# RWKV-7 stage of a hybrid decoder step: compact 32x32 within-chunk matrices, one inverse per chunk, and three tiles of 128 tokens in flight

## The chip, the cores and the metric

One core of one Trainium2 chip runs the whole program in one launch. The metric is the device time in microseconds (us) of an execution; 3264.97 us is the median of three runs of the kernel before. The engines are TensorE (PE in the profile; its weight loads have a row of their own, PEld), VectorE (DVE), ScalarE (ACT), GpSimd (POOL) and SyncE (SP, which here only issues DMAs). Each has its own queue and works it off in order; they meet by semaphores. TensorE writes PSUM (8 banks of 512 float32 in each of 128 partitions), and VectorE and ScalarE carry results from there to SBUF.

## What is computed

The reference is one inference step of a two-layer decoder on 1040 prompt positions (16 meta tokens and 1024 tokens) and 8 sample sequences of 8 tokens. Each layer has an input projection, an RG-LRU branch, an RWKV-7 branch, latent attention (prompt, then samples from a paged cache), gates, an output projection and a layer norm. Only the RWKV-7 branch is touched. It is, for 4 heads of 64 features:

```python
r, k, v = xr @ wr, xk @ wk, xv @ wv                 # x* = u + (u_prev - u) * mix[i]
decay = exp(-exp(-softplus(-(w0 + tanh(xw @ w1) @ w2)) - 0.5))
a = sigmoid(a0 + (xa @ a1) @ a2)
kk = (k * rk_kk) / norm(k * rk_kk);  k_mod = k * (1 + (a - 1) * rk_ka)
# for every token, state s is 64 x 64 for each head
sa = s @ (-kk)
s  = s * w + sa (outer) (kk * a) + v (outer) k_mod
o  = s @ r
# then: group norm of o for each head, + sum(r * k_mod * rk_rk) * v, times the gate
```

The kernels work it in chunks of 32 tokens. Within a chunk, the effect of the tokens on each other is a strictly lower triangular 32x32 matrix N for each head, and the factor wanted is the inverse of (I - N). It is built as a product of (I + N)(I + N²)(I + N⁴)(I + N⁸) for the parts of N within 16x16 blocks, with a correction for the part E between the two 16x16 blocks. Across chunks the state goes on serially.

## The kernel before

All is float32. A layer of the loop (`nc.Fori(0, DEPTH)`) runs five blocks one behind the other, each with its own semaphores and a barrier behind it: project, rwkv, prompt, sample, output (`BLOCKS`). The change lies in `rwkv_block` and in the constants.

The rwkv block works on 11 tiles of 128 tokens (`RT` = 9 tiles of prompt and 2 of samples), of 4 chunks each. The order of the stages is written out by hand in `RWKV_ORDER` (L547 to L566) as a list of (stage, tile, part), and each engine issues its own part of each stage in this order, so that the list is the order of all the queues. For tile t, the list has the products (`prod`), then the eleven steps of `SOLVE` for both halves of the heads (hf 0 and hf 1, two heads each), and beside each step, from `BESIDE`, pieces of the chunk recurrence of tile t-1 (`read`, `write`), of its output, and of the preparation of tile t+1. Two tiles are in flight, and the `mix` step of tile t+2.

The stages and their lines:

- `mix` (GpSimd, L688 to L693): difference of neighbouring tokens, times five gains, plus the input. Two of its three operations are 128x1280.
- `proj` (PE L731, ACT L940 to L943): r, k and v. `low` (PE L738, ACT L947, L948) and `lora` (PE L745, DVE L1002, ACT L952): the two low-rank paths, with the bias added by VectorE.
- `decay`, `sums` (DVE L1010 to L1017, PE L754 and L758, ACT L958 and L959), `keys_*` (DVE L1022 to L1041, GpSimd L698 to L709): decays, normalised keys, and the operands scaled by the decays.
- `bonus` (DVE L1046, and four operations of 128x64 in L1048). It signals `s_keys`, on which `flip` waits.
- `flip` (PE L768, eight transposes; ACT L964 and DVE L1055 copy them): operands with the features on the partitions.
- `prod` (PE L785, DVE L1060 to L1063): products of all 128 tokens with all 128 tokens, 256 columns wide, for each head; the masks keep the 32x32 blocks on the diagonal. So each matrix is held as 128x128 of which a quarter is used.
- The steps of `SOLVE` (PE L794 to L863, ACT L968 to L976, DVE L1071 to L1088): every product is a full 128x128 matmul, one for each head, and the transposed powers are made by TensorE too.
- `read` and `write` (PE L880, L882, L898, L900; DVE L1095, L1104): the recurrence from chunk to chunk, with matmuls of 64x32 and 32x64 weights and 64 columns.
- `out` (PE L910, L913), `norm` (DVE L1113 to L1123, GpSimd L713), `scale` (DVE L1133), `gate` (PE L921, DVE L1143 or L1148).

`run` shows how each queue is made:

```python
for stage, t, k in RWKV_ORDER:
    if stage in stages:
        stages[stage](t, k)
```

Of the kernel before, what the change touches and what calls it, by code (L numbers as in the profile page):

```python
# [18 lines left out]
ALU = mybir.AluOpType  # L19
# [55 lines left out]
C_ID, C_MD, C_ME, C_MS, C_MI, C_B32, C_ONE, C_GT, C_CAUS = range(9)  # L75
# [9 lines left out]
def constants():  # L85
    c = np.zeros((P, C_N), np.float32)
    i = np.arange(P)[:, None]
    j = np.arange(P)[None, :]
    sq = [i == j,
          (i < j) & (i // 16 == j // 16),  # L90
          (i // 32 == j // 32) & (i // 16 < j // 16),
# [145 lines left out]
def project_block(nc, m):  # L237
# [307 lines left out]
SOLVE = ["turn", "n2", "n2t", "n4", "n4t", "n8", "inv", "y", "ey", "wu", "wt"]  # L545
BESIDE = {
    "turn": [("read", -1, 0)],  # L547
    "n2": [("write", -1, 0), ("lora", 1, 0)],
    "n2t": [("read", -1, 1)],
    "n4": [("write", -1, 1)],  # L550
    "n4t": [("decay", 1, 0), ("read", -1, 2)],
    "n8": [("write", -1, 2), ("sums", 1, 0), ("keys_square", 1, 0)],
    "inv": [("read", -1, 3), ("keys_norm", 1, 0)],
    "y": [("write", -1, 3), ("keys_unit", 1, 0), ("out", -1, 0), ("keys_decay", 1, 0)],
    "ey": [("norm", -1, 0)],
    "wu": [("scale", -1, 0), ("bonus", 1, 0)],
    "wt": [("mix", 2, 0), ("gate", -1, 0), ("flip", 1, 0)]}
FRONT = ["mix", "proj", "low", "lora", "decay", "sums", "keys_square", "keys_norm", "keys_unit", "keys_decay", "bonus", "flip"]
RWKV_ORDER = [(f, 0, 0) for f in FRONT] + [("mix", 1, 0)]
for _t in range(RT + 1):  # L560
    _steps = [("prod", 0, 0), ("proj", 1, 0), ("prod", 0, 1), ("low", 1, 0)]
    for _s in SOLVE:
        _steps += [(_s, 0, 0), (_s, 0, 1)] + BESIDE[_s]
    RWKV_ORDER += [(_s, _t + _d, _k) for _s, _d, _k in _steps if 0 <= _t + _d < RT]

def rwkv_block(nc, m):
# [5 lines left out]

    sem, layer, const = m.sem, m.layer, m.const
    s_ld = sem("s_ld2")
    s_mix = sem("s_mix")
# [6 lines left out]
    s_ex = sem("s_ex")  # L584
    s_sg = sem("s_sg")
    s_cum = sem("s_cum")
    s_p = sem("s_p2")
    s_ss = sem("s_ss")
    s_rn = sem("s_rn")
    s_km = sem("s_km")  # L590
    s_pk = sem("s_pk")
    s_keys = sem("s_keys")
    s_fl = sem("s_fl")
    s_fla = sem("s_fla")
    s_flv = sem("s_flv")
    s_prod = sem("s_prod")
    s_prode = sem("s_prode")
    s_pe = {k: sem("s_pe_" + k) for k in SOLVE}
    s_ev = {k: sem("s_ev_" + k) for k in SOLVE}
    s_z0 = sem("s_z0")  # L600
# [4 lines left out]
    s_o2 = sem("s_o2")  # L605
    s_var = sem("s_var2")
    s_cen = sem("s_cen")
    s_gr = sem("s_gr")
    s_on = sem("s_on")
# [3 lines left out]
    s_pool = sem("s_pool2")  # L613
    s_sto = sem("s_sto2")
    (rkw, w1, w2, prow, s_in, s_out, s_run, du, xm, tw, r_sb, k_sb, v_sb, wa, sg, logd, dec, kk, sq, ss, bb, km,
     rk, sc4, nkt, bt, kt, rt, bh, kh, bonus, fm, pc, ndt, nd, net, akt, n2, n2t, n4, n4t, n8, z, y, ey, wu, qm,
     akv, wt, u, ob, stats, mv, on) = carve(
        m.work, (2, 3, WA), (2, 2 * LORA), (2, WA), (7, WA), (NB, 2, HD), (1 + NB, 2, HD), (2, 2, HD), (2, P),
        (5, 2, P), (2, P), (WA,), (WA,), (3, WA), (2 * WA,), (WA,), (WA,), (4, WA), (WA,), (WA,), (4, 4),
        (WA,), (WA,), (WA,), (2, 4), (2, WA), (WA,), (WA,), (WA,), (3, WA), (3, WA), (3, WA), (2, 2, 4 * P),  # L620
        (3, 2, P // CH), *([(2, 2, P)] * 9), (2, 4, 2 * P), *([(2, 2, P)] * 3), (2, 2, 4 * P), (2, 2, HD), (2, P),
        (2, P), (WA,), (4, 6), (4, 4), (WA,))
    ident = const[:, 0:P]
    LOGD = 0.5 * float(np.exp(-0.5))

    def sqc(n):
        return const[:, n * P:(n + 1) * P]

    def halves(x):

        return x.rearrange("p (o n) -> p o n", o=1).to_broadcast([P, 2, P])
# [1395 lines left out]
```

## Time and profile before

| | us |
|---|---|
| median of 3 runs | 3264.97 (3263.72 to 3268.33) |
| the profiled execution, its own time | 3273.61 |
| its span, from first to last instruction | 3271.9 |
| rwkv block, layer 0: from 332.82 to 850.89 | 518.07 |
| rwkv block, layer 1: from 1950.53 to 2467.60 | 517.07 |
| PE busy over the span | 2721.1 (83%) |
| DVE, ACT, POOL busy over the span | 1485.3, 609.9, 449.0 |
| mean granted TensorE clock | 0.850 |

The block's ends are the memset of L1153 and the first copy of the prompt block (L1445). In the rows, times are us from the start of the span. A busy PE is one that has a matmul in its pipe, and says nothing of its pace.
### The profile page before, as it was taken

The page shows a single profiled execution, that of the slowest core. Times are in us where ns is not written, and L with a number is a line of the kernel's source. Part 1 is how long each engine was busy: PE and PEld are TensorE (multiplying, and loading weights), DVE is VectorE, ACT ScalarE, POOL GpSimd, SP SyncE. Part 2 cuts the span into 40 slices and gives each one's busy share as a digit, 9 for nine tenths or more (in the row PEclk, how much of TensorE's full clock was granted, in tenths as well). Part 3 has the DMA queues.
Part 4 walks back from the last instruction along what each step waited for, and adds up shares of the span by engine and source line. Part 5 has one row for each costly group of instructions (what it writes and reads, how often), then busy time and mean ns, then how long its engine had stood idle before and what let it go on. Part 6 is the DMA issues. An engine that isn't in the chain of part 4 may idle for free. (4 is left out here: it accounts for less than half of the span.)

```text
span 3271.9 us, 44984 instructions
## 1 busy us (share of the span) xinstructions
PE 2721.1 (83%) x18372; PEld 1832.9 (56%) x18372; DVE 1485.3 (45%) x3599; ACT 609.9 (19%) x1658; POOL 449.0 (14%) x425
## 2 busy tenths in 40 slices
PE   5899588778788887998988986777887888889988
PEld 3556466666555555664444655666664556556644
DVE  1220366665355654553323104666654545645523
ACT  0210122221222221120012102222212222211200
POOL 0000322222000002220201002222210000032112
PEclk9999788887787777888998997888887777778989
DMA  5020000000100004442121100000001000144331
GB/s 171 33 49 0 29 1 1 1 1 1 40 1 1 1 14 167 175 146 104 68 83 33 17 29 0 1 1 1 1 1 40 1 1 1 30 183 174 116 116 59
DMA packets 50798, 154.70 MB, mean 47 GB/s; under 512 B 15104, under 2 KB 19456, under 8 KB 41408
## 3 DMA queue, kind: packets, MB, share of 16 engines
q1 hardware_dynamic: 38304, 76.30, 7.5%
q0 software_dynamic: 12288, 75.51, 6.2%
q8 instruction: 148, 2.42, 0.3%
q14 instruction: 58, 0.48, 0.0%
HBM read 134.21 MB, written 17.38 MB: 46 GB/s over the span
## 5 line engine op out<-in xcount | busy, mean ns | idle before, releaser
L363 PE MATMUL psum<-work 128*128 128x368 f32 (+1 forms) x1632 | 513.6, 477 | 41.9 <-DMA work<-w_z 41.9
L363 PEld LDWEIGHTS psum<-work 128*128 128x128 f32 (+1 forms) x1632 | 308.7, 189 | 246.6 <-DMA work<-w_z 42.1
L1268 PE MATMUL psum<-work 96*128 96x512 f32 (+5 forms) x480 | 232.8, 616 | 53.8 <-DVE work L1454 45.1
L1862 PE MATMUL psum<-work,mixed 128*128 128x512 f32 (+1 forms) x576 | 255.7, 603 | 19.8 <-DMA work<-w_out 19.8
L1296 PEld LDWEIGHTS psum<-work 128*128 128x128 f32 (+2 forms) x1440 | 197.4, 206 | 105.3 <-issue 54.3
L1296 PE MATMUL psum<-work 128*128 128x64 f32 (+2 forms) x1440 | 208.8, 305 | 45.2 <-DVE work L1329 45.1
L1559 POOL DMA_INDIRECT work<-cache_ckv,pages x64 | 60.9, 951 | 1064.5 <-SPq L1544 830.3
L1429 ACT ACTIVATE work<-psum,work 128x512 f32<-128x512 f32 (+5 forms) x240 | 135.8, 568 | 381.0 <-DVE work L1313 381.0
L1862 PEld LDWEIGHTS psum<-work,mixed 128*128 128x128 f32 (+1 forms) x576 | 107.9, 189 | 156.2 <-issue 136.0
L1610 PE MATMUL psum<-work,ub 32*64 32x256 f32 x2048 | 145.7, 448 | 28.6 <-issue 23.7
L1268 PEld LDWEIGHTS psum<-work 96*128 96x128 f32 (+1 forms) x480 | 90.9, 223 | 126.6 <-issue 79.2
L1736 DVE STREAM_TRANSPOSE work<-work 128x1024 f32<-128x1024 f32 x128 | 150.4, 1213 | 12.6 <-DMA work<-cache_kr,pages 12.6
L976 ACT COPY work<-psum 128x256 f32<-128x256 f32 (+1 forms) x264 | 93.7, 355 | 299.3 <-PE psum L794 117.5
L1282 PE MATMUL psum<-const_sb,work 128*128 128x128 f32 (+1 forms) x720 | 121.0, 302 | 8.8 <-ACT work L1429 8.7
L731 PE MATMUL psum<-work 128*128 128x256 f32 x264 | 98.2, 546 | 34.0 <-POOL work L693 34.0
L1746 DVE TENSOR_REDUCE work<-psum 128x1 f32<-128x1024 f32 x32 | 39.2, 1225 | 191.6 <-PE psum L1610 191.6
L1309 DVE TENSOR_REDUCE work<-psum 128x1 f32<-128x512 f32 (+5 forms) x240 | 122.9, 544 | 4.9
L1610 PEld LDWEIGHTS psum<-work,ub 32*64 32x64 f32 x2048 | 67.0, 150 | 92.6 <-issue 86.9
L1639 PE MATMUL psum<-work,ckv 128*64 128x256 f32 x1024 | 117.6, 382 | 0.7 <-ACT ckv L1698 0.7
L1329 DVE COPY work<-psum 128x512 f32<-128x512 f32 (+5 forms) x240 | 108.6, 480 | 6.4 <-PE psum L1282 4.9
L1908 DVE SCALAR_TENSOR_TENSOR work<-work,psum 128x512 f32<-128x512 f32 (+1 forms) x36 | 23.1, 683 | 192.2 <-PE psum L1862 192.2
L731 PEld LDWEIGHTS psum<-work 128*128 128x128 f32 x264 | 73.2, 287 | 63.8 <-issue 48.2
(256 smaller groups left out, 4378.4 us busy)
## 6 DMA issues: line engine op xcount, KB each, us to landing
work<-w_z SPq DMA_DIRECT2D x4, 2560.0 KB, 10.4
work<-w_out SPq DMA_DIRECT2D x4, 2048.0 KB, 11.5
work<-xres SPq DMA_DIRECT2D x16, 512.0 KB, 4.2
xres<-work SPq DMA_DIRECT2D x16, 512.0 KB, 2.9
xres<-x_tok SPq DMA_DIRECT2D x1, 4416.0 KB, 18.0
work<-xT SPq DMA_DIRECT2D x1, 4416.0 KB, 28.9
work<-w_z SPq DMA_DIRECT2D x2, 2048.0 KB, 9.1
o_ckv<-ckv SPq DMA_DIRECT2D x2, 1104.0 KB, 10.3
```

Of the source, the lines that this page charges most:

```text
L363: last = nc.tensor.matmul(zb[i % 2][n][rows, 0:G], w_ring[:, g % 2, k, lo:lo + Z_W[i]], xT[:, k, span(n)], start=k == 0, stop=k == DK - 1)
L731: last = nc.tensor.matmul(bank[6 + i // 2][:, (i % 2) * WA:(i % 2 + 1) * WA], xm[:, x, k, :], rkw[:, k, i, :], start=k == 0, stop=k == 1)
L1268: last = nc.tensor.matmul(score_bank(i, b)[0:n, 0:w], qt[0:96, h % 2, lo:lo + n], kt[0:96, h % 2, a:a + w], start=True, stop=True)
L1282: last = nc.tensor.transpose(m.bank[4 + (at + g) % 2][0:w, (c % 4) * P:(c % 4) * P + n], pr[0:n, i % 2, c * P:c * P + w], ident[0:n, 0:n])
L1296: last = nc.tensor.matmul(out, pT[0:w, i % 2, c * P:c * P + n], val[0:w, c, h * VD:(h + 1) * VD], start=c == 0, stop=c == t)
L1309: last = nc.vector.tensor_reduce(sm[0:n, b:b + 1], score_bank(i, b)[0:n, 0:w], AX, ALU.max)
L1329: nc.vector.tensor_copy(dst[0:w, :, 0:n], src[0:w, :, 0:n]).then_inc(s_pte, 1)
L1429: last = nc.scalar.activation(pr[0:n, i % 2, a:a + w], score_bank(i, b)[0:n, 0:w], ACT.Exp, bias=mx[0:n, i % 2:i % 2 + 1], scale=SCALE, ac ...
L1610: last = nc.tensor.matmul(m.bank[a][64 * s:64 * s + 64, 0:KEYS * CH], m.qrep[half][r, c // 2, (c % 2) * H_C * NS + b * NS:(c % 2) * H_C * ...
L1639: last = nc.tensor.matmul(m.bank[6 + n % 2][64 * s:64 * s + 64, 0:R], pT[:, n % 2, j, 64 * s:64 * s + 64], pgc[:, n % RING, s, j * R:(j + ...
L1736: last = nc.vector.transpose(kt[:, half, s], pgc[:, n % RING, s, :].rearrange("p (j k n) -> p j k n", j=KEYS, k=2) [:, :, half, :])
L1862: last = nc.tensor.matmul(yb[t % 2][half][0:n, :], m.mixed[:, k, lo:lo + n], wo[:, k, half * 512:half * 512 + 512], start=k == 0, stop=k = ...
```

## The change

It rewrites the order and nearly all stages of the block. What it computes stays the same.

- **Compact matrices.** `prod` multiplies only the four 32x32 blocks on the diagonal, by 32 matmuls of 64x32 weights and 64 columns in place of 8 of 64x128 and 256 columns. The four matrices of each head (N, and three others) stand side by side in one buffer `X` of 128x512 for each tile of tokens (chunk and row on the partitions; head, matrix and column along them; two deep), made by one masked multiply of 128x512; E is a second one of 128x128.
- **Products of 32x32 blocks.** `small` multiplies them: 16 matmuls of 32x32 weights and 32 columns, one for each head and chunk, each in its own 32x32 part of TensorE's array, all into one PSUM bank. All copies and sums of the solve are 128x128. The transposed powers are made by VectorE's 32x32 transpose.
- **One inverse.** The correction by E is folded into the factor (`mid`, `zf`), and the factor is applied once (`wu`), in place of `y`, `ey` and `wu`. `SOLVE` has 9 steps, for all heads at once.
- **Three tiles in flight.** `norm`, `centre`, `finish` and `gate` work on tile t-2. Nearly all buffers that this needs are two or three deep. The order has RT+2 rounds.
- **Work moved.** `mix` goes from GpSimd to VectorE, with 3 of its 5 outputs; the other two are folded into the weights of `low` (`wl`, once a layer). The products of GpSimd's `keys_decay` go to VectorE. The LoRA bias becomes a 33rd row of the weights, and ScalarE reads PSUM directly. ScalarE gets both copies of `flip`, the squares of the keys (4 with a sum, `accum_out`), the bonus (4 of 128x64), the copy of the output, and the centring (4 of 128x64). GpSimd keeps two `pow` of 128x4. One small DMA (a row of `prow`) is added, and `w1` is loaded ahead of `rk_w`.

The core of the diff:

```diff
-SOLVE = ["turn", "n2", "n2t", "n4", "n4t", "n8", "inv", "y", "ey", "wu", "wt"]
+SOLVE = ["prod", "n2", "z1", "z2", "z3", "mid", "zf", "wu", "wt"]
+BESIDE = {
+    "prod": [("low", 1, 0), ("read", -1, 0), ("norm", -2, 0)],
+    "n2": [("proj", 1, 0), ("lora", 1, 0), ("write", -1, 0)],
+    "z1": [("read", -1, 1), ("decay", 1, 0), ("centre", -2, 0)],
+    "z2": [("write", -1, 1), ("sums", 1, 0), ("finish", -2, 0)],
+    "z3": [("read", -1, 2), ("keys_norm", 1, 0), ("gate", -2, 0)],
+    "mid": [("write", -1, 2), ("unit", 1, 0)],
+    "zf": [("read", -1, 3), ("keys_decay", 1, 0)],
+    "wu": [("write", -1, 3), ("flip", 1, 0), ("out", -1, 0)],
+    "wt": [("bonus", 1, 0), ("mix", 2, 0)]}
...
+            def prod(t, _):
+                pe.wait_ge(s_fle, 2 * t + 2)
+                for hf in range(2):
+                    for i in range(2):
+                        for c in range(C4):
+                            for p in range(2):
+                                f = fm[64 * p:64 * p + 64, t % 2, hf]
+                                at = hf * P + i * 2 * CH
+                                last = nc.tensor.matmul(
+                                    bank[2 + p][rows(c), at:at + 2 * CH],
+                                    f[:, (2 + i) * P + CH * c:(2 + i) * P + CH * (c + 1)],
+                                    f[:, 0:2 * P].rearrange("p (e n) -> p e n", e=2)[:, :, rows(c)],
+                                    start=True, stop=True)
+                last.then_inc(s_pe["prod"], 1)
+            def small(t, bank_, lhs, rhs):
+                for g in range(H_B):
+                    for c in range(C4):
+                        last = nc.tensor.matmul(bank_[rows(c), g * CH:(g + 1) * CH], lhs[rows(c), g, 0:CH],
+                                                rhs[rows(c), g, 0:CH], start=True, stop=True)
+                return last
...
+            def z1(t, _):
+                pe.wait_ge(s_turn["n2"], t + 1)
+                pe.wait_ge(s_pow["n2"], t + 1)
+                small(t, bank[5], n2t, n2).then_inc(s_pe["z1"], 1)
+                pe.wait_ge(s_x, 3 * t + 3)
+                pe.wait_ge(s_akv, t + 1)
+                small(t, bank[6], n2, z[:, 0]).then_inc(s_pe["z1"], 1)
...
+            def wus(t, _):
+                pe.wait_ge(s_z, 4 * t + 4)
+                for hf in range(2):
                     for p in range(2):
+                        for c in range(C4):
+                            last = nc.tensor.matmul(out[rows(c), hf, :, p, :], z[rows(c), 4, 2 * p + hf, :],
+                                                    na[rows(c), t % 2, :, head(hf, p)], start=True, stop=True)
...
             def out(t, _):
                 for hf in range(2):
+                    for i in range(2):
+                        for p in range(2):
+                            for c in range(C4):
+                                x = u[rows(c), hf, p * HD:(p + 1) * HD] if i == 0 else \
+                                    v_sb[rows(c), t % 3, head(hf, p)]
+                                last = nc.tensor.matmul(bank[p][rows(c), P + hf * HD:P + (hf + 1) * HD],
+                                                        X[rows(c), t % 2, 2 * p + hf, (2 * i + 1) * CH:(2 * i + 2) * CH],
+                                                        x, start=False, stop=i == 1, skip_group_check=True)
...
+            def mix(t, _):
+                link(nc.vector.tensor_tensor(du, prev, now, ALU.subtract))
+                for j, i in enumerate((0, 2, 3)):
+                    for k in range(2):
+                        last = nc.vector.scalar_tensor_tensor(xm[:, j, k, :], du[:, k, :], gain(i, k), now[:, k, :],
+                                                              ALU.mult, ALU.add)
...
+                nc.vector.transpose(flat(nd), X[:, t % 2, :, 0:CH]).then_inc(s_x, 1)
+                nc.vector.tensor_tensor(z[:, 0], X[:, t % 2, :, 0:CH], four(ident_c), ALU.add).then_inc(s_x, 1)
```

In one round the new order gives TensorE: `prod` 32 matmuls, `low` 4, `n2` 16 and 16 (the second with 64 columns), `proj` 6 of 256 columns, `lora` 2 of 256, `z1` and `z2` twice 16 each, `sums` 3 of 256 columns and 2 of 4, `z3`, `mid` and `zf` 16 each, `wu` 16 of 128 columns, `flip` 8 transposes, `out` 32, `wt` and `gate` 2 transposes each, and `read` and `write` 8 for each of 4 chunks, as before.

## Rows read from the trace of the kernel before

**Rows 1.** Windows of stretches of layer 0's block: front, nine tiles, end

```profile
core 0: us, PE busy (x) PEld busy (x) DVE busy (x) ACT busy (x) POOL busy (x), PEclk, DMA share, GB/s
332.82:373.27 40.45, 11.46 (x35) 8.48 (x35) 12.01 (x20) 4.62 (x12) 15.81 (x12) 0.55 0.15 59
410.54:583.46 172.92, 137.98 (x1224) 113.22 (x1224) 109.85 (x292) 37.05 (x112) 45.94 (x40) 0.86 0.00 1
583.46:795.02 211.56, 171.55 (x1530) 140.84 (x1530) 133.71 (x366) 46.31 (x140) 51.94 (x47) 0.86 0.00 1
831.50:850.89 19.39, 12.73 (x146) 10.71 (x146) 7.08 (x32) 0.00 (x0) 1.01 (x1) 0.51 0.08 32
```

**Rows 2.** Windows within one tile, from one flip to the next

```profile
583.46:588.12 4.66, 3.98 (x17) 2.77 (x17) 0.97 (x2) 0.59 (x1) 0.00 (x0) 0.50 0.00 0
588.12:591.60 3.48, 3.48 (x14) 2.69 (x12) 1.69 (x4) 0.00 (x0) 0.00 (x0) 0.79 0.00 0
...
603.60:616.90 13.30, 12.80 (x143) 11.55 (x141) 9.67 (x27) 3.51 (x11) 3.50 (x4) 1.00 0.01 1
616.90:625.70 8.80, 1.45 (x5) 0.56 (x4) 8.70 (x24) 0.53 (x2) 7.98 (x7) 0.69 0.00 1
```

**Rows 3.** Timeline of that tile's last 6 us: start, us, engine line, what

```profile
619.79 3.04 DVE L1133 SCALAR_TENSOR_TENSOR work<-work 128x64 f32<-128x64 f32 x4
...
622.64 2.51 POOL L693 TENSOR_TENSOR work<-work,ub 128x1280 f32<-128x1280 f32 x1
...
623.20 2.62 DVE L1048 SCALAR_TENSOR_TENSOR work<-work 128x64 f32<-128x64 f32 x4
...
625.87 1.97 PE L768 MATMUL psum<-const_sb,work 128*128 128x128 f32 x8 [2.29 <-DVE work L1048]
```

**Rows 4.** Chain that ended last: 32 records of 512 columns at full clock

```profile
3158.22 13.73 PE psum L1862 x32
```

**Rows 5.** Timeline, a write of one chunk at clock 1.00, and its successor

```profile
815.85 0.34 PE L898 MATMUL psum<-work 32*64 32x64 f32 x4
...
816.25 0.33 PE L900 MATMUL psum<-work 32*64 32x64 f32 x4
816.51 0.44 PE L818 MATMUL psum<-const_sb,work 128*128 128x128 f32 x2
```

**Rows 6.** Timeline, a read of one chunk at clock 0.50

```profile
833.85 0.43 PE L880 MATMUL psum<-work 64*32 64x64 f32 x4
...
834.49 0.43 PE L882 MATMUL psum<-work 64*32 64x64 f32 x4
```

**Rows 7.** Groups by form: busy, mean ns, for DVE and ACT operations

```profile
L1063 DVE TENSOR_TENSOR work<-psum,const_sb 128x512 f32<-128x512 f32 x44 | 30.0, 681 | 0.0
L1305 DVE TENSOR_TENSOR psum<-psum,const_sb 128x128 f32<-128x128 f32 x128 | 38.3, 299 | 55.9 <-PE psum L1268 53.8
L1017 DVE TENSOR_TENSOR work<-work 128x256 f32<-128x256 f32 x22 | 9.2, 418 | 0.0
L1104 DVE SCALAR_TENSOR_TENSOR work<-work,psum 128x64 f32<-128x64 f32 x176 | 41.6, 278 | 101.9 <-PE psum L900 101.9
L1705 ACT COPY cq<-psum 128x64 f32<-128x64 f32 x32 | 4.5, 226 | 51.8 <-PE psum L1630 51.8
L1429 ACT ACTIVATION_READ_ACCUMULATOR work<-psum,work 128x1 f32 x192 | 37.4, 195 | 0.0
L969 ACT COPY work<-psum 128x128 f32<-128x128 f32 x44 | 11.9, 271 | 0.0
L1736 DVE STREAM_TRANSPOSE work<-work 128x1024 f32<-128x1024 f32 x128 | 150.4, 1213 | 12.6 <-DMA work<-cache_kr,pages 12.6
```

**Rows 8.** Windows in the last tile's solve: PE always busy, clock low

```profile
806.00:809.00 3.00, 3.00 (x26) 2.71 (x26) 0.52 (x2) 0.54 (x2) 0.00 (x0) 0.50 0.03 5
...
812.00:815.00 3.00, 3.00 (x27) 2.60 (x27) 1.63 (x5) 0.00 (x0) 0.00 (x0) 0.53 0.00 0
```

**Rows 9.** Timeline, GpSimd's first operation of the block, behind the weights' DMAs

```profile
342.30 0.61 POOL L688 TENSOR_TENSOR work<-ub 128x256 f32<-128x256 f32 x1 [127.87 <-DMA work<-swkv]
```

More of the change, by code:

```diff
@@ L854, in wus @@
[L854 to L863 removed]
+                    last.then_inc(s_fl, 1)
@@ new lines, in bonus_, with take, stage @@
+            def bonus_(t, _):
+                act.wait_ge(s_bon, t + 1)
+                if t >= 3:
+                    act.wait_ge(s_on, t - 2)
+                for h in range(H_B):
+                    last = nc.scalar.activation(heads(bv[:, t % 3])[:, h], heads(v_sb[:, t % 3])[:, h], ACT.Copy,
+                                                scale=sc4[:, h:h + 1])
+                last.then_inc(s_bv, 1)
+            def take(name, after, to, done):
+                def stage(t, _):
+                    act.wait_ge(s_pe[name], after(t))
+                    nc.scalar.copy(flat(to), bank[5][:, 0:P]).then_inc(done, 1)
+                return stage
@@ new lines, in centre @@
+            def centre(t, _):
+                act.wait_ge(s_nb, t + 1)
+                if t >= 1:
+                    act.wait_ge(s_on, t)
+                for h in range(H_B):
+                    last = nc.scalar.activation(heads(xh)[:, h], heads(ob)[:, h], ACT.Identity, scale=mv[:, h, 3:4],
+                                                bias=nb[:, h:h + 1])
+                last.then_inc(s_xh, 1)
+            act.wait_ge(s_ld, N_LD)
+            run({"low": low, "proj": proj, "lora": lora, "sums": sums, "flip": flip, "bonus": bonus_, "n2": squares,
+                 "z1": take("z1", first_of_two, n4, s_pow["n4"]), "z2": take("z2", first_of_two, n8, s_pow["n8"]),
+                 "mid": take("mid", lambda t: t + 1, mid, s_mid), "wu": wus, "wt": wts, "out": out, "centre": centre})
@@ L1161 @@
+            last.then_inc(s_fold, 1)
+            dve.wait_ge(s_gnt, 1)
+            nc.vector.tensor_copy(gnb, bank[4][:, 0:2 * P:P])
+            run({"mix": mix, "decay": decay, "keys_norm": keys_norm, "unit": unit, "keys_decay": keys_decay,
+                 "bonus": bonus_, "prod": prod, "n2": squares, "z1": z1, "z2": z2, "z3": z3, "zf": zf, "read": read,
+                 "write": write, "norm": norm, "centre": centre, "finish": finish, "gate": gate})
 Q_TILES = [(t * P, min(P, TP - t * P)) for t in range(RT_P)]
```

624 lines of the change are left out of this document (296 added, 328 removed).

## The prediction

> **What bounds the kernel now.** I read the windows over the rwkv block first, then those within one tile, then the timeline at that tile's end. A tile runs from one `flip` to the next. Four tiles lie between 410.54 and 583.46 and five between 583.46 and 795.02 [rows 1], so a tile takes 384.5 / 9 = 42.7 us. In these nine tiles PE is busy 80% at a mean clock of 0.86, VectorE 63%, ScalarE 22%, GpSimd 25% (of which two `mix` operations of 2.4 to 2.5 us are half). Within a tile there are two parts [rows 2]. For 33.4 us, to 616.90, PE hardly rests. Then come 8.8 us in which it works 1.45 us, and VectorE 8.70. There, four 128x64 operations of VectorE (L1133) take 3.04 us and four others (L1048) 2.62 us while GpSimd's `mix` runs beside them, and the next `flip` waits for L1048 [rows 3]; such operations take 0.28 us undisturbed (L1104) [rows 7]. The idle stretch costs twice, for after it the clock is 0.50 for some 8 us [rows 2]. So the block is bound by PE for three quarters of a tile and by a chain through VectorE and GpSimd for the rest.
>
> **What the change does to PE.** Prices at full clock first. 32 records of 512 columns take 13.73 us [rows 4], 0.429 each, so 0.213 for 256 columns and 0.107 for 128; a full-width weight load holds narrower matmuls at about 0.11 too. A `write` of a chunk is 8 matmuls, 16 records; the fourth of its four groups starts 0.40 us after the first, and the operation behind it 0.66 us after the first [rows 5]: 16 x 0.027 = 0.43 and a change-over of about 0.2. At clock 0.50 a `read`'s groups lie 0.213 us apart [rows 6], 0.053 a record.
>
> Before, one tile has 22 records of 256 columns (4.7 us), about 156 wide ones at 0.107 (16.7) and 128 small ones at 0.027 (3.5): 24.9 us. That this took 33.4 is the low clock of the first 8 us (some 4 us) and about 0.1 us for each of some 45 hand-overs. The method holds, so I use it on the new order.
>
> After, per round:
> - Wide: `proj` 12 x 0.213 = 2.6; `lora` 4 x 0.213 = 0.85; `sums` 6 x 0.213 + 4 x 0.107 = 1.7; `low` 8 x 0.107 = 0.85; 12 transposes at 0.107 = 1.3. Together 7.3 us, against 21.4 before.
> - Small: `prod` 32 matmuls, eight `small` products of 16 = 128, the value product 16, `wu` 16, `out` 32, `read` and `write` 64. That is 288 matmuls, 576 records. **This is the unknown price**: no row shows 32x32 weights with 32 columns. Nearest is a record of 64 columns, 0.027 [rows 5], the upper bound if fewer columns don't cost more. If four blocks of the array really work at once, 32 columns need 27 / 4 = 7 ns: the lower bound. I take 0.027, since every record must still be issued: 15.6 us.
> - 27 groups of one shape, each with a change-over of 0.1 to 0.2 us [rows 5]; I take 0.15: 4.0 us.
> - Stalls: `z3`, `mid`, `zf`, `wu`, `flip` follow each other through one copy (0.27, L969) or one sum of VectorE (0.30, L1305) [rows 7] and have only a `read` or `write` of 0.43 between them. I count 0.3 us each: 1.5 us.
>
> Sum 28.4 us at full clock. `proj` can follow 4 us of small matmuls, at whose end the clock may be low; for that I add a tenth, **P = 31 us a round** where now it is 42.7.
>
> A rule speaks against the packing. The Trainium skill, "TensorEngine Tiling (Array Packing)", Instruction Overhead, says that each matmul has about 60 cycles of overhead, so that a dimension already small shouldn't give the tiling factor; at 2.4 GHz that is an estimated 25 ns a record and would make the 15.6 us 14.4. It excludes the 7 ns, and the trace agrees in so far as no record comes faster than 27 ns.
>
> **What it does to the other engines.** VectorE, per round: 3 operations of 512 columns at 0.68, 13 of 256 at 0.42, two of `decay` 0.65 together, 14 of 128 at 0.30, 4 transposes (1.21 for 1024 columns, so 0.15 to 0.30; I take 0.25), reads and writes 4 x 0.42 and 8 x 0.28, `norm` and trifles 1.7 [rows 7]: 2.0 + 5.5 + 0.65 + 4.2 + 1.0 + 3.9 + 1.7 = 19 us, where it has 27. That `mix` (2.2 of it) comes onto VectorE costs nothing while 12 us of slack stand beside it; it stands last in the round, one tile ahead of its use. ScalarE: 2.4 for four passes of 512, 3.8 for those of 256, 1.1 for four of 128 (L969), 0.5 for `low`, 12 of 64 columns at 0.23 (L1705) and four reads of the sum at 0.195 (L1429): 11 us [rows 7]. One place where it might be late: `centre` waits for VectorE's `nb` ahead of the copy of N⁸, on which `z3` waits; `sums` (1.7 us of PE) covers it. GpSimd keeps 2 us, and with it goes what slowed L1048 and L1133. The added DMA is small beside the weights, which land 9.5 us into the block [rows 9]; `w1` first or not changes nothing, since PE waits for all six.
>
> **The block.** The first `flip` comes 40.45 us into it [rows 1], `prod` some 2.6 us later. Of these 43 us go about 5.5 (`mix` on GpSimd, now done while the weights load), 5 (the disturbed bonus) and 2.5 (GpSimd's products): 30 us. Then 11 rounds, the first 5 us lighter (no reads of a tile before); then the last tile's four chunks and its norm, 19.4 us now [rows 1], 20 with the longer way over ScalarE. Together 45 + 11 P, against 518. Both layers alike: time = 3265 - 2 x (518 - 45 - 11 P) = 2319 + 22 P. The profiled execution took 3273.6 for a span of 3271.9, 8.6 more than the median; taken from its own time it is 3010, and by the median 3001. **P = 31 gives 3001 us.**
>
> **Rivals.**
> 1. *The clock stays low for much of a round.* For: in the last tile PE was busy without a break from 806 to 815, with 128-column work and two chunks' small matmuls, and the clock stayed at 0.50 [rows 8]; and the new rounds have still less wide work, 7.3 us in 31. Against: it rose each time during `prod` and `proj` [rows 2], `proj` is kept, and the idle stretch ahead of which it fell goes. If wide work and reads and writes double, but the issue of the others doesn't: 14.6 + 6.8 + 448 x 0.027 + 5.5 = 39 us, 3177; half of this effect 34 to 35 us, 3075. Chance 0.25.
> 2. *Blocks that write one bank queue up.* All four blocks of `small`, of the value product and of `wu` write one bank. Then each takes its columns alone: `small` 16 x 2 x 0.027, as in the sum; the value product 32 x 0.053 = 1.7 for 0.86; `wu` 32 x 0.107 = 3.4 for 0.86. P = 34.4, 3076 us. Two row groups in different banks do overlap in `read`; on one bank no row shows it. Chance 0.08. The Trainium skill, the same page, "Gotcha 1: PSUM Pressure", says that row tiles cannot access one bank at the same time; no run so far shows it.
> 3. *A new wait between engines takes PE's place*, at the narrow chain of `mid` to `flip` or at a buffer too few: 4 us a round, P = 35, 3089. The queues are in order, and one late ScalarE copy holds all behind it; but PE has work of other tiles in between. Chance 0.07.
> 4. *Slower.* The clock stays low throughout, and the small record goes with the clock as the reads' did, 0.053 [rows 6]. Then 14.6 + 576 x 0.053 + 5.5 = 50.6 us, 3432. It decides from P = 43, where 2319 + 22 P passes 3265: at a low clock all along, from about 0.040 a small record. Against it stand the same facts as against the first. Chance 0.08.
>
> **How the numbers follow.** My forecast, P from 28 to 33, has 0.52: 2935 to 3045. The rivals have 0.25, 0.08, 0.07 and 0.08. The range is 2920 to 3170: below, small records at 22 ns with few stalls (P = 27.3); above, the first rival nearly whole. It leaves out the fourth and a little on either side. A measurement of this kernel tells about 0.2%, 6.5 us, from no change; "same" would need P within 0.3 us of 43, so 0.02. Faster 0.90, slower 0.08.
>
> **What would show it.** A window between two flips of some 31 us with PE busy above 90% and VectorE near 60%; a `small` product of 32 records in 0.85 us; `flip` idle before it under 1 us; POOL under 3 us a round; a granted clock above 0.85. A clock below 0.7 speaks for the first rival, with `small` at 1.7 us a product for the fourth; `wu` above 3 us for the second; PE idle more than 5 us a round for the third. Blocks outside rwkv should take what they take now; if not, the formula is wrong too.

## The result, and the profile after

The changed kernel takes 2847.02 us (median of 8 runs, 2838.87 to 2860.68) where the kernel before takes 3264.34 on the same chip (8 runs): a ratio of 0.8724, 95% interval 0.8704 to 0.8745. That is 417 us faster where I had forecast 264, and below my range of 2920 to 3170. The profiled execution took 2848.68 us for a span of 2847.0.

Windows over layer 0's rwkv block: front, five rounds, two single rounds, three rounds, end (they answer to [rows 1, 2]; columns as there).

```profile
334.94:358.88 23.94, 9.19 (x36) 6.91 (x37) 7.51 (x30) 5.76 (x20) 1.14 (x1) 0.71 0.27 99
358.88:474.55 115.67, 106.41 (x2849) 87.58 (x2849) 74.91 (x254) 48.46 (x174) 8.87 (x8) 0.84 0.02 4
474.55:499.08 24.53, 21.97 (x625) 18.16 (x623) 16.18 (x59) 10.60 (x37) 2.18 (x2) 0.91 0.01 3
499.08:522.02 22.94, 20.15 (x622) 16.60 (x622) 16.58 (x60) 10.46 (x37) 2.17 (x2) 1.00 0.02 4
522.02:601.00 78.98, 73.06 (x2054) 60.37 (x2055) 53.56 (x188) 34.08 (x119) 6.54 (x6) 0.87 0.02 4
601.00:636.76 35.76, 24.57 (x686) 19.79 (x672) 15.89 (x74) 7.29 (x21) 3.03 (x3) 0.65 0.05 20
```

The `flip` of the second tile starts at 379.45 and that of the eleventh at 594.56: nine rounds in 215.1 us, 23.9 us each. I had 31. A round that is at full clock throughout takes 22.94. PE is busy 88% of it, VectorE 72%, ScalarE 46%, GpSimd 9%. The whole block takes 301.8 us (334.94 to 636.76); my formula 45 + 11 P gives 308 with P = 23.9, and layer 1's block takes 306.0 (1741.09 to 2047.10). So the formula held within 2%, and P was wrong. Outside the two blocks nothing moved that matters, 2239 us where there were 2237: the costliest projection of another block (1632 matmuls) is busy 513.6 us in the trace of before and 515.1 in that of after, and the last one (576 matmuls) 255.7 and 256.0.

The timeline of TensorE in the round at full clock, cut to the parts where terms of my sum can be read:

```profile
499.08 1.09 PE L754 MATMUL psum<-const_sb,work 128*128 128x128 f32 x8
500.10 1.10 PE L888 MATMUL psum<-work 32*32 32x64 f32 x64
...
501.50 0.86 PE L766 MATMUL psum<-work 64*32 64x64 f32 x64
502.28 1.09 PE L713 MATMUL psum<-ub,work 128*64 128x128 f32 x8
503.30 0.31 PE L854 MATMUL psum<-work 64*32 64x64 f32 x4
...
504.49 0.45 PE L777 MATMUL psum<-work 32*32 32x32 f32 x32 [0.53 <-DVE work L1112]
504.76 0.66 PE L790 MATMUL psum<-work 32*32 32x64 f32 x32
505.36 2.86 PE L724 MATMUL psum<-work 128*128 128x256 f32 x12
508.14 1.13 PE L731 MATMUL psum<-work 33*128 33x256 f32 x4
...
509.86 0.75 PE L777 MATMUL psum<-work 32*32 32x32 f32 x64
510.54 0.31 PE L854 MATMUL psum<-work 64*32 64x64 f32 x4
...
511.13 0.70 PE L777 MATMUL psum<-work 32*32 32x32 f32 x59
512.82 0.25 PE L777 MATMUL psum<-work 32*32 32x32 f32 x5 [0.99 <-issue]
...
519.17 0.31 PE L854 MATMUL psum<-work 64*32 64x64 f32 x4 [0.82 <-DVE work L1160]
...
520.17 1.08 PE L831 MATMUL psum<-work 32*32 32x128 f32 x32 [0.33 <-DVE work L1122]
...
522.02 1.09 PE L754 MATMUL psum<-const_sb,work 128*128 128x128 f32 x8
```

Matmuls overlap and their ends are modelled, so a price is read from one start to the next. Two `small` products (L777, 64 records) start at 509.86 and the read behind them at 510.54: 0.68 us, **10.6 ns a record**, the change-over included, where I had taken 27. One product and its follower are 0.27 us apart (504.49, 504.76): 8.4 ns. The lone products `z3` and `mid`, 32 records between a transpose or a read and a write, take 0.38 and 0.40 with their change-over, 12 ns. `prod` (L766) takes 0.78 for 64 records, 12 ns; the value product (L790) 0.60 for 32, 19 ns; `out` (L888) 1.03 for 64, 16 ns; `wu` with its 128 columns (L831) 1.00 for 32, 31 ns.

### The profile page after: what moved, and what is told of

Its sections match the earlier page's. It is cut to its first block and busy times, and to the rows that moved or that the text cites. A ratio compares the mean times of both kernels' runs of the same rounds, so it can differ in the third digit from the quotient of the medians.

```text
span 2847.0 us, 58782 instructions
## 1 busy us (share of the span) xinstructions
PE 2448.8 (86%) x25328; PEld 1610.4 (57%) x25328; DVE 1256.3 (44%) x3309; ACT 636.6 (22%) x1856; POOL 244.8 (9%) x249
## 5 line engine op out<-in xcount | busy, mean ns | idle before, releaser
L364 PE MATMUL psum<-work 128*128 128x368 f32 (+1 forms) x1632 | 515.1, 478 | 40.9 <-DMA work<-w_z 40.9
L1923 PE MATMUL psum<-work,mixed 128*128 128x512 f32 (+1 forms) x576 | 256.0, 604 | 20.8 <-DMA work<-w_out 20.8
L1343 PEld LDWEIGHTS psum<-const_sb,work 128*128 128x128 f32 (+1 forms) x720 | 93.7, 174 | 23.3 <-ACT work L1490 20.3
L1671 PE MATMUL psum<-work 32*64 32x256 f32 x2048 | 101.4, 508 | 0.0
L1700 PEld LDWEIGHTS psum<-work,ckv 128*64 128x64 f32 x1024 | 71.6, 137 | 43.3 <-issue 11.8
```

Of the source, the lines that this page charges most:

```text
L364: last = nc.tensor.matmul(zb[i % 2][n][rows, 0:G], w_ring[:, g % 2, k, lo:lo + Z_W[i]], xT[:, k, span(n)], start=k == 0, stop=k == DK - 1)
L1343: last = nc.tensor.transpose(m.bank[4 + (at + g) % 2][0:w, (c % 4) * P:(c % 4) * P + n], pr[0:n, i % 2, c * P:c * P + w], ident[0:n, 0:n])
L1671: last = nc.tensor.matmul(m.bank[a][64 * s:64 * s + 64, 0:KEYS * CH], m.qrep[half][r, c // 2, (c % 2) * H_C * NS + b * NS:(c % 2) * H_C * ...
L1700: last = nc.tensor.matmul(m.bank[6 + n % 2][64 * s:64 * s + 64, 0:R], pT[:, n % 2, j, 64 * s:64 * s + 64], pgc[:, n % RING, s, j * R:(j + ...
L1923: last = nc.tensor.matmul(yb[t % 2][half][0:n, :], m.mixed[:, k, lo:lo + n], wo[:, k, half * 512:half * 512 + 512], start=k == 0, stop=k = ...
```

## The experiments

All ratios are to the kernel before on the same chip; the kernel after stands at 0.8724. Differences in us are those of the medians; the kernel before took 3264 to 3272 us beside them, so that up to 8 us of a difference can be the chip's (the ratios alone give 126 us where the block order below shows 134). A kernel's mean round is taken from the first transpose of its first `flip` in layer 0 to the last transpose of its last one, over ten rounds: 23.7 us for the kernel after (358.9 to 596.1).

### Does a record cost 10.6 ns? Each product twice

```
-                for g in range(H_B):
+                for g in [g for _ in range(2) for g in range(H_B)]:
```

> Nothing is left out: each of the eight `small` products is issued twice, 256 more records of 32 columns a round, 22 rounds. Theory A (what the profile of after shows: a record on the diagonal blocks costs 10.6 ns at clock 1.00, because the four blocks work at once): 256 x 0.0106 = 2.7 us a round, 60 us in all, some 66 with the low-clock stretches, 2.1 to 2.4%. Theory B (the floor of the prediction, 27 ns of issue for a record, the cheapness in the profile being an artefact of modelled ends): 6.9 us a round, 152 us, 5.3%. Theory C (products are hidden behind VectorE): under 20 us.

Measured: 2963.71 us, ratio 0.9082 (0.9044 to 0.9120), 117 us more than after. Neither number fits by itself: the trace shows two prices. A product and its repetition, and the next pair:

```profile
511.88 1.35 PE L777 MATMUL psum<-work 32*32 32x32 f32 x128
513.16 0.31 PE L854 MATMUL psum<-work 64*32 64x64 f32 x4
...
513.75 0.89 PE L777 MATMUL psum<-work 32*32 32x32 f32 x81
515.93 0.61 PE L777 MATMUL psum<-work 32*32 32x32 f32 x47 [1.29 <-issue]
```

128 records in 1.28 us are 10.0 ns each, as theory A has it. But then, in the middle of a product, TensorE stands still for 1.29 us with nothing that it waits for ("issue"). In the stretch from 384 to 600 such gaps ahead of L777 sum to 18.8 us in 15 places, against 2.3 us in 2 for the kernel after. So half of the surplus of 5.3 us a round is records at 10 ns, as theory A has them, and most of the rest is gaps of another kind, which neither theory had; they are taken up below.

### Why is it cheap? The second pass in one block

The second pass of each product was put into the block of chunk 0:

```
+                for g in range(H_B):
+                    for c in range(C4):
+                        last = nc.tensor.matmul(bank_[rows(0), g * CH:(g + 1) * CH], lhs[rows(0), g, 0:CH],
+                                                rhs[rows(0), g, 0:CH], start=True, stop=True)
```

> Nothing is left out: as the doubled kernel, but the second pass of each product issues all its 32 records in the one block of chunk 0 (operands and outputs on partitions 0 to 31). Theory A (four blocks at once are the reason of the 10.6 ns): a record there takes 27 to 42 ns, 256 of them 6.9 to 10.9 us a round, 152 to 240 us more than the kernel after. Rival (the 10.6 ns is the rate of issue, and where the records lie does not matter): 2.7 us a round, about 60 us more, as the doubled kernel with diagonal records.

Measured: 3135.09 us, ratio 0.9593 (0.9558 to 0.9628): 288 us more than after, 171 more than with the pass on the diagonal. At full clock the trace has the two passes side by side (L777 the diagonal one, L781 the one in a single block):

```profile
508.16 0.45 PE L777 MATMUL psum<-work 32*32 32x32 f32 x32
508.44 1.14 PE L781 MATMUL psum<-work 32*32 32x32 f32 x31
509.39 0.25 PE L794 MATMUL psum<-work 32*32 32x64 f32 x3
509.42 0.19 PE L781 MATMUL psum<-work 32*32 32x32 f32 x1
```

The first 32 records take 0.28 us, the 31 of the second pass 0.98 (508.44 to 509.42): 8.8 against 31.6 ns. Same instruction, same shape, same number: that is 3.6 times. Theory A held, and the rival did not. But the place is not all that differs. In the single block the four matmuls of a head also write the same columns of PSUM one after the other, and what that costs is in the 31.6 and was not measured apart; the next run, with the place alone changed, has 22.5 ns.

The total went over the 240 us of theory A's upper end. 256 records at 31.6 ns are 8.1 us a round, of the 13.1 that a round gets longer; over the whole run the granted clock is 0.814 against 0.861 for after. The gaps of the run before did not come, though the records are as many: from 384 to 600 TensorE waits for "issue" once.

```profile
PE psum L781 <- issue: 0.7, 1, 0.7
```

### The same records, another order

```
-                for g in range(H_B):
-                    for c in range(C4):
+                for c in range(C4):
+                    for g in range(H_B):
```

> Nothing is left out: `small` loops over the chunks outside and the heads inside, so that eight records in a row lie in the same block before the next block is taken. Theory A (neighbouring records overlap because they lie in different blocks): the products lose most of the overlap, 256 records a round at 27 to 42 ns in place of 10.6: 4 to 8 us a round, 90 to 176 us slower. Rival (rate of issue alone): the same time within 0.2%.

Measured: 2980.79 us, ratio 0.9109 (0.9093 to 0.9124), 134 us slower than after, inside theory A's 90 to 176, though by another sum than its 27 to 42 ns a record. This edit adds no instruction and writes nothing twice; it only puts eight records in a row into one block, where after has two, those of one matmul, before the next block. From its timeline, at full clock:

```profile
489.00 1.51 PE L777 MATMUL psum<-work 32*32 32x32 f32 x64
490.44 0.31 PE L854 MATMUL psum<-work 64*32 64x64 f32 x4
```

64 records in 1.44 us, 22.5 ns, where after has 0.68 us. Three of its rounds in the windows:

```profile
478.29:508.30 30.01, 29.96 (x625) 25.49 (x622) 16.83 (x60) 10.52 (x38) 2.17 (x2) 0.72 0.01 3
508.30:539.77 31.47, 31.47 (x624) 26.92 (x622) 16.83 (x59) 10.47 (x37) 2.17 (x2) 0.67 0.01 2
539.77:567.18 27.41, 27.32 (x626) 23.38 (x623) 16.51 (x60) 10.46 (x38) 2.18 (x2) 0.81 0.01 3
```

The mean is 29.6 us. The price alone explains half of it: 256 x 12 ns = 3.0 us of the 6.1 that a round gets longer. The rest goes with the clock, 0.67 to 0.81 in these rounds, though PE never rests in them; that it is the clock's doing is what is left of the sum, not a measurement. That the kernel comes near my forecast round and time (31 and 3001) is in part chance: only these 256 of my 576 records got dear.

### Is it the rows or the columns of the array?

```
-                    ... lhs[rows(c), g, 0:CH],
-                                                rhs[rows(c), g, 0:CH], ...
+                    ... lhs[rows(0), g, 0:CH],
+                                                rhs[rows(0), g, 0:CH], ...
```

> What is changed in the computation: the products of `small` for chunks 1 to 3 are computed from chunk 0's operands (partitions 0 to 31), and land where they belong; so the number and size of all instructions is that of the kernel after, and four neighbouring records share their row block but lie in four column blocks. If distinct column blocks are enough for the overlap: the same time within 0.3%. If records that share a row block queue up: 256 records at 27 to 42 ns in place of 10.6, 4 to 8 us a round, 90 to 176 us slower.

Measured: 2885.59 us, ratio 0.8823 (0.8808 to 0.8838), 1.1% above after. The pair of products stands in its timeline as

```profile
517.04 0.75 PE L777 MATMUL psum<-work 32*32 32x32 f32 x64
517.73 0.31 PE L854 MATMUL psum<-work 64*32 64x64 f32 x4
```

0.69 us for 64 records, as in after. Records that read the same 32 partitions but write four different column blocks overlap as well as diagonal ones; distinct output blocks are enough. The 1.1% miss the 0.3% that I had asked for, and are far from the 90 us of records that queue up. They are not in the records; the clock of the run was 0.842 for 0.861, and why I can't say. The converse, four row blocks into one column block of one bank, was not tried, since their writes to the same partitions and bank would race.

### The gaps called issue: each product four times

> Nothing is left out: each product of `small` is issued four times (768 more records a round, all on the diagonal blocks). The doubled kernel cost 117 us more, 5.3 us a round, where its own records take 8.7 ns each in bursts; 2.1 us a round of it were gaps called issue, in the middle of products. Theory A (TensorE's program is brought in by the instruction queue in packets of 16 KB, and behind a hundred or two of such short records it is not there yet): the gaps grow much more than the bursts, at least 10 us of issue gaps a round, the round at least 16 us longer, 350 us more in all, records in bursts still at 8.7 to 10.6 ns. Rival (the gaps come from something else, one or two a round): 768 x 0.0106 + 2 = 10 us a round, 220 us more.

Measured: 3317.44 us, ratio 1.0168 (1.0148 to 1.0188): 470 us more than after, 21.3 us a round. From 410 to 584, less than four of its rounds of 44.9 us, the waits of TensorE are

```profile
PE psum L777 <- issue: 32.1, 22, 2.5
PE psum L857 <- issue: 2.0, 1, 2.0
PE psum L854 <- issue: 1.6, 1, 1.6
```

with 2.3 more at L875, L873 and L766: 38.0 us in 174, 9.8 a round, just under the 10 that theory A asked as the least. Its other two numbers held (16 us a round and 350 in all). A burst of 128 records took 1.22 us at full clock (515.59 to 516.81), 9.5 ns each, but 1.9 us where the clock was low. The timeline shows how the gaps are spaced:

```profile
499.54 1.16 PE L777 MATMUL psum<-work 32*32 32x32 f32 x113 [1.56 <-issue]
...
503.27 0.31 PE L857 MATMUL psum<-work 64*32 64x64 f32 x1 [2.01 <-issue]
503.51 1.92 PE L777 MATMUL psum<-work 32*32 32x32 f32 x126
507.37 1.93 PE L777 MATMUL psum<-work 32*32 32x32 f32 x128 [1.94 <-issue]
511.10 0.26 PE L777 MATMUL psum<-work 32*32 32x32 f32 x2 [1.80 <-issue]
```

From the gap at 499.54 to the one at 503.27 there are 113 records and 15 of a read, from there to the gap at 507.37 1 and 126, and to the one at 511.10 128: a gap every 127 or 128.

And the queues' view of a window of 33 us of this kernel, then of one round of the kernel after:

```profile
q8 instruction: 9, 0.15, 2.0%
```

```profile
q8 instruction: 5, 0.08, 1.6%
```

The first number is packets, the second MB: 16 KB each. A round of after executes 622 matmul records and as many weight loads on PE; 1244 instructions in five packets, 80 KB, are some 64 bytes each, so a packet carries 128 records, which is the number between the gaps. Longer stretches bear this out. From 384 to 600 the doubled kernel has 6534 records and 51 packets (6534 / 128 = 51.0), the one with the second pass in one block 5063 and 40 (39.6), the block-order kernel 4409 and 35 (34.4).

The times fit as well. In this kernel narrow windows of the DMA view place packets at 497.4, 500.7, 504.5, 508.5, 517.4 and 520.8, and the gaps end at 499.54, 503.27, 507.37, 511.10, 519.72 and 523.38: each 2.1 to 2.9 us behind a packet, and these are all the gaps from 496 to 524. While the gaps follow each other, a packet comes about 1.1 us behind the end of a gap, and the next gap ends some 2.6 later. That is 3.7 to 4.1 us for every 128 records, where the fast order needs 1.1 to 1.4; 128 records of 128 columns would take 128 x 0.107 = 13.7 us.

The rival, that 256 more records a round bring gaps whatever their pace, is met by the kernel with the second pass in one block: as many records as in the doubled kernel, half of its products' at 31.6 ns, and 0.7 us of issue gaps in 216 where the doubled kernel has 18.8 at L777 alone. That TensorE outruns its program is thus shown by counts and times that agree, though not by an edit of the fetch itself.

For the kernel after the gaps are small (4.0 us in nine rounds at L777 and L873), but they bound how far this road goes. Averaged over a round, the 768 records cost 27.7 ns each (21.3 us): 10 ns of burst, 12 of gaps (9.4 us more than in after), and the rest goes with a lower clock, 0.73 from 410 to 584. Where gap follows gap it is 29 to 32 ns (3.73 to 4.10 us for 127 or 128).

### The part that came off GpSimd, alone and undone

In the kernel before, `mix` alone was moved to VectorE; in the kernel after, it alone was moved back:

> Nothing is left out: the kernel before, with one part of the change alone: `mix` moved from GpSimd to VectorE (one subtraction and ten SCALAR_TENSOR_TENSOR of 128x128 a tile; VectorE is in order, and gets about 3 us more of work a tile). Theory A (the stall behind GpSimd's chain at the end of a tile in the kernel before, rows 2 and 3 of the prediction, is worth up to 8.8 us of TensorE idle time a tile, of which the tile's own chain of inverses gives back the most): 3 to 5 us a tile, 22 tiles, 66 to 110 us faster. Rival (the idle time is in the dependent chain of the inverse, and mix is hidden): within 0.5%.

> Nothing is left out: the kernel after, with `mix` back on GpSimd, as a chain of four operations on whole tiles with gains spread by stride (VectorE loses 3 us a round). Theory A (TensorE bounds the round at over 85% busy, and three tiles in flight leave each side engine a round of slack): within 0.7% of after. Rival (the chain on GpSimd slows VectorE by its port, as it did in the kernel before: L1048 three times as long beside it): 1 to 3 us a round slower, 22 to 66 us.

Measured: alone 3199.65 us, ratio 0.9803 (0.9778 to 0.9829), 67 us faster, at the low end of theory A's total. But a tile gained less than its 3 to 5 us: over the ten tiles from the first `flip` to the last it went from 42.3 to 39.7 us (373.3 to 796.6, and 365.8 to 762.7). Some 15 us more come from the front of the two blocks, where the first `flip` starts 7.5 us earlier. `flip` waits 0.80 at most tiles where it waited 2.29 [rows 3]. Undone in the kernel after: 2878.33, ratio 0.8820 (0.8796 to 0.8843), 31 us slower: theory A said 0.7% at most, it is 1.1%, and the rival holds. The groups by form of the two traces, for one operation of `keys_decay`, L1084 in after and L1096 with `mix` on GpSimd:

```profile
L1084 DVE TENSOR_TENSOR work<-work 128x256 f32<-128x256 f32 x9 | 3.8, 419 | 0.0
```

```profile
L1096 DVE TENSOR_TENSOR work<-work 128x256 f32<-128x256 f32 x8 | 14.2, 1771 | 0.0
L722 POOL TENSOR_TENSOR work<-work,ub 128x768 f32<-128x768 f32 x8 | 12.9, 1614 | 0.6
```

It takes 1.77 us for 0.42 while GpSimd's L722 runs beside it (456.10 and 455.98), two others take 0.72 and 0.75 beside shorter operations, and `flip` waits for VectorE 7.0 us in 216 where after has no such wait. So the move is worth 31 to 67 us of the 417. The compact products with the one inverse were not taken out alone; that they carry most of the change is what is left when this move and the next section's tile are counted.

### Two tiles in flight in place of three

```
-    "prod": [("low", 1, 0), ("read", -1, 0), ("norm", -2, 0)],
+    "prod": [("low", 1, 0), ("read", -1, 0)],
...
-    "wt": [("bonus", 1, 0), ("mix", 2, 0)]}
+    "wt": [("norm", -1, 0), ("centre", -1, 0), ("finish", -1, 0), ("gate", -1, 0), ("bonus", 1, 0), ("mix", 2, 0)]}
```

> Nothing is left out: the kernel after with norm, centre, finish and gate of a tile one round earlier, behind its last read (two tiles in flight, RT+1 rounds in place of RT+2). Theory A (the third tile in flight hides the chain centre, finish, gate, some 4 to 6 us of VectorE, ScalarE and GpSimd work in a row): each of 22 rounds gets 3 to 6 us longer and one round a layer falls away: 40 to 110 us slower. Rival (the slack of a round is enough with two): 10 to 48 us faster, by the shorter tail of the two layers.

Measured: 3004.96 us, ratio 0.9208 (0.9184 to 0.9232), 158 us slower than after; a round has 30.5 us, 6.8 more. Theory A held, but the time went beyond its 110 us. The wait is mostly in one place, 29.7 us in six waits from 384 to 600 (L899); a further 7.0 are at L779, and the rest of the 6.8 us I have not taken apart. The timeline has one whole:

```profile
435.31 0.37 ACT L996 COPY work<-psum 128x256 f32<-128x256 f32 x1 [1.31 <-PE psum L890]
...
437.02 1.01 POOL L699 TENSOR_TENSOR work<-work,const_sb 128x4 f32<-128x4 f32 x1 [9.73 <-DVE work L1175]
438.06 0.17 DVE L1179 SCALAR_TENSOR_TENSOR work<-work 128x4 f32<-128x4 f32 x1 [1.12 <-POOL work L699]
438.26 1.43 ACT L1004 ACTIVATE work<-work 128x64 f32<-128x64 f32 x4 [1.99 <-DVE work L1179]
...
440.67 0.69 PE L899 MATMUL psum<-const_sb,work 128*128 128x128 f32 x2 [4.81 <-DVE work L1188]
```

From the copy of the tile's result to its gate the work goes ScalarE, VectorE, GpSimd, VectorE, ScalarE, VectorE, and takes 5.4 us, in which TensorE stands at the gate with `prod` of the next tile queued behind it. The third tile in flight is what hides this chain.

### Orders that beat the change

In the trace of after, TensorE waits at the fourth read (6.0 us in 384 to 600) and at `wu` (3.2 us). I moved the gate product from slot `z3` to slot `mid`; then to slot `zf`; then there with its transposes three times over; and last, with the gate in `mid`, moved `unit` behind the fourth read:

```
-    "z3": [("read", -1, 2), ("keys_norm", 1, 0), ("gate", -2, 0)],
-    "mid": [("write", -1, 2), ("unit", 1, 0)],
-    "zf": [("read", -1, 3), ("keys_decay", 1, 0)],
+    "z3": [("read", -1, 2), ("keys_norm", 1, 0)],
+    "mid": [("write", -1, 2), ("gate", -2, 0)],
+    "zf": [("read", -1, 3), ("unit", 1, 0), ("keys_decay", 1, 0)],
```

> Nothing is left out: the kernel after with the gate product of tile t-2 (four matmuls, 0.37 us) issued behind the write of the third chunk (slot `mid`) in place of slot `z3`. Theory A (TensorE waits 0.8 us a round at the fourth read for L1160, and the low clock of about 8 us in most rounds follows that thinly filled stretch): 0.3 to 1.0% faster (8 to 28 us). Rival (the wait only moves elsewhere): within 0.2%.

> Nothing is left out: the gate product is issued in slot `zf` behind the fourth read, in the middle of the wait of 0.85 us for L1122 that the kernel with the gate in slot `mid` showed. Theory A (what counts is TensorE's own waits at that place): 0.2 to 0.4 us a round less than with the gate in `mid`, some 0.3% faster than it. Rival (VectorE is the late one there: L1200 of 0.60 us now stands between the fourth read and the keys, and `flip` waits for it instead): the same or up to 0.5% slower than with the gate in `mid`.

> Nothing is left out: as the kernel with the gate in slot `zf`, but its two transposes are issued three times over, four more 128x128 matmuls a round (0.7 us of extra work in a wait of 0.85). Theory A (the granted clock falls behind the thinly filled stretch at the fourth read and `wu`): the clock stays at 1.00 in more rounds, and in spite of more work the time is the same or up to 1.5% shorter than that kernel. Rival (the fall has nothing to do with that stretch): 0 to 0.7 us a round slower, up to 0.5%.

> Nothing is left out: the kernel with the gate in slot `mid`, and `unit` (two VectorE operations of 0.42 us) moved behind the fourth read's VectorE step, so that L1122 is not queued behind it and `wu` starts at once. Theory A (`wu` waits 0.85 us a round in VectorE's queue): 0.3 to 0.8 us a round less than that kernel, 7 to 18 us faster. Rival (the keys are what VectorE has to deliver for `flip`, and the wait goes there): within 0.2% of it.

| kernel | median us | ratio to before, 95% |
|---|---|---|
| after | 2847.02 | 0.8724 (0.8704 to 0.8745) |
| gate in `mid` | 2835.02 | 0.8684 (0.8663 to 0.8704) |
| gate in `zf` | 2839.55 | 0.8699 (0.8678 to 0.8719) |
| gate in `zf`, three times | 2836.79 | 0.8694 (0.8676 to 0.8711) |
| gate in `mid`, `unit` in `zf` | 2825.49 | 0.8654 (0.8637 to 0.8671) |

The last is 0.8% faster than after, with intervals apart; the first is 0.5% better, with intervals that just meet; between the others the measurement does not decide. So with the gate in `mid` theory A held with 12 us of its 8 to 28; in `zf` it did not (not faster than in `mid`), which is the rival's side; the filled kernel can't be told from either of its theories; and for `unit` the 10 us fall in theory A's 7 to 18, with intervals that still touch. The wait at the read did go (6.0 to 0.3 us with the gate in `mid`), and appeared at `wu` (3.2 to 7.6), since VectorE has `unit` queued ahead of the sum that `wu` needs; moving `unit` took that one away and made `flip` wait up to 1.0 us (6.0 us in seven waits from 384 to 580). What is gained each time is the difference.

The clock remains open. In after, each of the four falls from 384 to 475 comes behind the stretch of the fourth read, here one of them, and the same stretch of a later round (540 to 544, PE as little busy, the same wait of 0.82 us) brings none. The fall at 560 comes elsewhere, behind an issue gap of 1.17 us at 559.31:

```profile
420.00:424.00 4.00, 2.84 (x114) 2.25 (x118) 3.84 (x13) 1.13 (x6) 1.17 (x1) 1.00 0.02 4
424.00:428.00 4.00, 4.00 (x52) 3.19 (x40) 3.67 (x11) 1.17 (x2) 0.00 (x0) 0.52 0.02 4
...
540.00:544.00 4.00, 2.84 (x99) 2.30 (x101) 3.87 (x14) 0.27 (x1) 1.16 (x1) 1.00 0.01 4
544.00:548.00 4.00, 3.88 (x155) 3.23 (x156) 3.87 (x12) 2.75 (x7) 0.00 (x0) 1.00 0.02 4
```

With the wait filled, the clock of the stretch 388 to 552 was 1.00, without the filling 0.97, in after 0.92, each in one execution; but over the whole program the five executions have 0.865 to 0.873 with the filling and 0.863 to 0.871 without, and the filled kernel is 2.8 us faster with intervals that overlap nearly whole. That idle PE invites the fall agrees with this, and is not settled; that it is not the only cause is plain from the block-order kernel, where PE was busy throughout at 0.67 to 0.81.

## Why the prediction was wrong, step by step

**The step that failed** is "I take 0.027, since every record must still be issued". I had put the lower bound at 7 ns, "if four blocks of the array really work at once"; they do, and the trace has 8.4 to 10.6 ns. Not counting reads and writes, 448 of the 576 small records with their 19 change-overs stood in my sum at 448 x 0.027 + 19 x 0.15 = 14.9 us; in the round at full clock they take 1.03 + 0.78 + 0.27 + 0.60 + 0.68 + 0.68 + 3 x 0.39 + 1.00 = 6.2. That is -8.7 us a round. The reasoning from issue was never read from a row.

The rows had it otherwise. 0.429 us for 512 columns [rows 4] are 0.84 ns a column, so that a record of 64 columns by itself would take an estimated 54 ns. A write's took 27 [rows 5]: two of them already ran at once, and 27 was no floor of issue. By the same 0.84 a record of 32 columns alone takes 27 ns, one of 128 columns 107. The kernel after has 8.4 to 12 for the first and 31 for the second, and 16 to 19 for 32x32 blocks with 64 columns: two to three and a half at once throughout. I had leant on a page for the floor as well: the Trainium skill, "TensorEngine Tiling (Array Packing)", Instruction Overhead, with its 60 cycles (an estimated 25 ns). The kernel after contradicts it where neighbours lie in different blocks: 8.4 to 10.6 ns a record where products follow each other, 17 to 21 for a matmul of two records. The block-order run, where neighbours share a block, has 22.5 ns a record, which the 27 ns of 32 columns with some overlap explain as well, so it doesn't bear the page out. The measurement decides: the figure is not a cost of each record.

**The other terms** nearly cancel. Wide products 8.5 us for 7.3 (eight records of `low` 1.02, not 0.85; twelve of `proj` 2.78, not 2.6). Reads and writes 8 x 0.63 = 5.0 for 4.6. Stalls, gaps included, 3.2 for 1.5, as what is left of the round (the waits that the timeline shows are 2.7). `wu` was among my places. Not counted were the fourth read, which waits for VectorE's update of the state (L1160, 0.82), the wait behind VectorE's transpose (L1112, 0.53) and the issue gap (0.99). The low clock 1.0 for 2.6, taken as 23.9 less the 22.94 of the round at full clock. Sum: 31 - 8.7 + 1.2 + 0.4 + 1.7 - 1.6 = 24.0, against 23.9; with two terms taken as what is left, it closes by construction. And 2319 + 22 x 23.9 = 2845, against 2847, is closer than its parts, by luck: the blocks took 301.8 and 306.0 for 308 each, 8 us less, while the formula's base came from a median 9 us below the profiled execution, and the rest of the program took 2 us more.

**The range** missed because of the same step: its lower end took small records at 22 ns, though the text bounded them at 7 and called the price the unknown one. With 31 - 8.7 = 22 us a round, the range would have had to reach down to 2803.

**Rival 1** (the clock stays low for much of the round): no. 0.86 in the whole run, 6 to 8 us of low clock in most rounds. **Rival 2** (blocks that write one bank queue up): no; `wu` takes 1.00 us, not 3.4. The rule cited there, the Trainium skill, same page, "Gotcha 1: PSUM Pressure", that row tiles cannot access one bank at the same time, does not show here: four row blocks writing four partition blocks of one bank overlap. **Rival 3** (a new wait between engines): not with three tiles in flight, some 3 us of stalls in many places; with two it is 4.8 us in one place. **Rival 4** (slower): no in this kernel. **The other engines**: VectorE 16.6 us for 19, ScalarE 10.5 for 11, GpSimd 2.17 for 2; `mix` on VectorE was rightly costed at nothing, and its removal from GpSimd is worth 31 us even now.

## What to carry to other kernels

When a price is unknown between two bounds, the bounds belong in the range, and a rule about issue needs a row that shows issue as the limit. Small matmuls that lie in different blocks of the array should follow each other in turns, chunk inside and head outside: that order alone is worth 134 us here. When more than a packet's 128 such records follow each other, the next limit is the arrival of the program itself; that wide and narrow products are then better mixed than sorted is likely, and was not tried.

## What the runs showed of the hardware

- 32x32 matmuls of 32 columns, per record (weight load and matmul; a float32 matmul has two), each at clock 1.00: 8.4 to 10.6 ns on the diagonal blocks (12 where 32 of them stand alone), 10.8 with one row block and four column blocks, 22.5 with eight in a row in one block, 31.6 with all in one block and four matmuls in a row onto the same columns.
- With 128 records in a 16 KB packet of the instruction queue, TensorE outran its program: gaps of 0.6 to 2.5 us, 9.8 us a round with 1024 such records in a round beside 366 others. In the trace of that kernel the six gaps from 496 to 524 ended 2.1 to 2.9 us behind a packet, and where one followed the other 3.7 to 4.1 us passed from end to end.
- With products issued twice the gaps were over 18.8 us in 216 where all records lay on the diagonal (10 ns each), and 0.7 where half of them lay in one block (31.6 ns each).
- TensorE's clock was 0.67 to 0.81 in rounds in which it never rested, when its small records lay in one block after another, and 0.84 to 1.00 with the same records on the diagonal.
- A VectorE operation of 128x256 took 1.77 us for 0.42 beside a GpSimd operation of 128x768 on SBUF, and 0.72 to 0.75 beside shorter ones.
